# A transformer layer on one core: the norm weights and conv taps in one load, a second queue for x, an earlier weight tile, and the rows of x worked on by halves

## The chip, the core and the metric

One NeuronCore of a Trainium2 chip runs the whole kernel. The metric is the device time of one execution in microseconds, the median of several runs. Engines are named as in the profile: PE is TensorE (PEld its weight loads), DVE is VectorE, ACT is ScalarE, POOL is GpSimd, SP is SyncE, which here only issues DMAs.

## The reference, cut to what matters

One layer for 256 tokens of width 1024, all in float32: an RMS norm of `x`, a projection by `w_in`, three branches (block attention with 8 heads, a gated delta rule with 8 heads after a short causal convolution, attention to a memory of 256 rows), a gated mix of the three, and a product-key expert layer that gathers 16 experts for each of 8 heads and each token. The change touches the beginning only:

```python
h = rms_norm(x, attn_norm_g)
proj = h @ w_in
moba_qkv, dn_qkv, b_raw, a_raw, z, mem_q, gate_raw = jnp.split(proj, offsets, axis=-1)
...
mem_h = rms_norm(mem, mem_norm_g)
mem_k, mem_v = jnp.split(mem_h @ w_mem_kv, 2, axis=-1)
```

`b_raw` and `a_raw`, 8 columns each, are the "gate columns"; the first product that needs all of `h` otherwise is the value part of `moba_qkv` (1024 columns).

## The kernel before, in words

Every engine runs its own list of instructions in the order in which its block is written, and waits on semaphores; nothing reorders them. Only SP issues loads before the expert layer.

**Opening loads (SP, L503 to L517).** The two chunks of `x` (128 rows each, `xin`), the identity (`cst[:, 0:P]`), nine small loads that stack the conv taps and the norm weights as 127 rows of 128 numbers in `rows_sb` (one load for each weight), then three tiles of `w_in` (128x1024, in `raw`), then `load_rest`: the gate columns `wba_t`, the memory, two key tables and the rest of the constants. Later tiles follow as their places come free.

**Norm and turn.** ACT squares the first chunk and DVE the second (L610, L1133); DVE forms the variance, ACT the root, DVE the reciprocal, and DVE multiplies each chunk by it (`scale_in`, L1142). PE turns the stacked rows once (L1732), so that every norm weight becomes a column `cols`, and then turns `xin` block by block (`turn_in`, L1745): one call turns four 128x128 blocks of one chunk, half of its 1024 columns. The order is in `TURNS`: first half of both chunks, then second half of both. DVE multiplies each turned half by the norm weight on its way out of PSUM (`turned_in`, L1151) into `hraw`. PE keeps itself busy with products of zeros meanwhile (`idle_products`, L1726).

**Splitting in two.** Every float32 matrix is used as a sum of two rounded parts. ACT makes the high part (`high` for a weight tile, L626; L720 for `hraw`), and POOL or DVE the low part, the difference (`low`, L1039 on POOL and L1124 on DVE; L1164 for `hraw`). A product is then three matmuls, high by high, high by low, low by high (L1768 to L1770). A weight tile counts as ready when its low part is made (`lo_ready`); the halves of h when `s_hlo` has grown.

**First products.** `gate_rows` multiplies `hraw` itself by the gate columns (L1758, 8 blocks times 2 chunks, half of the depth at each call). `values("mv", k, ...)` adds the contribution of block k of `w_in`'s value columns, 12 matmuls of 128x512. The order on PE before is: `gate_rows(0)`, values 0 and 1, `gate_rows(1)`, the key tables, values 2, the turns of the memory, values 3 to 7, and then the tiles of the first heads. Everything later (heads, memory attention, branches, expert layer) follows in a fixed order.

Of the kernel before, what the change touches and what calls it, by code (L numbers as in the profile page):

```python
# [115 lines left out]
def hybrid_layer(nc, cst_d, where, x_d, mem_d, rows, w_in, in_tiles, a_log, dt_bias, ffn_g, w_kv, kv_tiles, branch_tiles, w_out,  # L116
                 w_q, keys1, keys2, peer_uv, out_d):
    with ExitStack() as ctx:
# [273 lines left out]
        pair_bank = (0, 1, 0, 1, 4, 5, 4, 5)  # L392
        TURNS = ((0, 4), (2, 5), (1, 6), (3, 7), (5, 6), (7, 7), (6, 5), (4, 4))
# [107 lines left out]
        def _(sp):  # L501
            for c in range(NC):
                sp.dma_start(xin[:, c, :], x_d[c * P:(c + 1) * P, :]).then_inc(s_x, 16)  # L503
            sp.dma_start(cst[:, 0:P], cst_d[:, 0:P]).then_inc(s_cst, 16)
            for first, src in rows:
                sp.dma_start(rows_sb[first:first + src.shape[0], :], src).then_inc(s_rows, 16)
# [96 lines left out]
        def _(act):  # L603
# [9 lines left out]

            for n in ("gate0", "gate1", "z_kept", "att_kept", "dn_kept"):
                act.sem_inc(names[n].sem, 1)
# [101 lines left out]
            for half in range(2):  # L717
                high("mv", 0, half)
                act.wait_ge(d_hT, 2 * half + 2)
                act.activation(hT[:, 0, 4 * half:4 * half + 4], hraw[:, 4 * half:4 * half + 4], ACT.Copy).then_inc(s_hhi, 1)  # L720
            high("mv", 0, 2)
            norm_in(1)
# [7 lines left out]
            act.wait_ge(s_cst, 32)  # L730
# [19 lines left out]
            act.wait_ge(s_hlo, 3)  # L750
# [284 lines left out]
        def _(pool):  # L1035
# [28 lines left out]
            pool.wait_ge(s_hlo, 1)  # L1064
# [50 lines left out]
        def _(dve):  # L1115
# [10 lines left out]
            def scale_in(g):  # L1126

                half2 = slice(g * NC, (g + 1) * NC)
                if g:
                    dve.wait_ge(a_sq, 3)  # L1130
                else:
                    dve.wait_ge(s_x, 16 * NC)
                    dve.tensor_tensor_reduce(out=hraw[:, 0:4, :].rearrange("p k t -> p (k t)"), in0=xin[:, 1, :], in1=xin[:, 1, :], scale=1.0,  # L1133
                                             scalar=0.0, op0=ALU.mult, op1=ALU.add, accum_out=ss4[:, 1:2]).then_inc(d_sq, 1)
                    dve.wait_ge(d_sq, 1)
                    dve.wait_ge(a_sq, 1)
                dve.tensor_scalar(var4[:, half2], ss4[:, half2], 1.0 / D, EPS, ALU.mult, ALU.add).then_inc(d_var, 1)
                dve.wait_ge(a_std, g + 1)
                dve.reciprocal(rstd4[:, half2], var4[:, half2]).then_inc(d_rstd, 1)
                dve.wait_ge(d_rstd, g + 1)  # L1140
                for s in range(g * NC, (g + 1) * NC):
                    dve.tensor_scalar(xin[:, s, :], xin[:, s, :], rstd4[:, s:s + 1], None, ALU.mult).then_inc(d_xn, 1)  # L1142
# [11 lines left out]

            scale_in(0)
            dve.wait_ge(p_cols, 1)
# [21 lines left out]
            dve.wait_ge(s_hhi, 3)  # L1178
            dve.tensor_tensor(memhT[:, 1], memraw, memhT[:, 0], ALU.subtract).then_inc(s_hlo, 1)
            dve.wait_ge(s_cst, 32)  # L1180
# [537 lines left out]
        def _(pe):  # L1718
# [11 lines left out]
            pe.wait_ge(s_cst, 16)  # L1730
            pe.wait_ge(s_rows, 16 * len(rows))
            pe.transpose(ps[:, 0, 0:R_FFN + KT], rows_sb[0:R_FFN + KT, :], ident[0:R_FFN + KT, 0:R_FFN + KT]).then_inc(p_cols, 1)  # L1732

            def turn_in(n):

                b, bank = TURNS[n]
                s, half = b // 2, b % 2
                pe.wait_ge(d_xn, s + 1)
# [23 lines left out]

            gate_rows(0)
# [213 lines left out]
            values("mv", 0, range(4), x2)  # L1977
            values("mv", 1, range(4), x2)
# [4 lines left out]
            ins.then_inc(p_keys, 1)  # L1983
            values("mv", 2, range(4), x2)
# [3 lines left out]
            pe.wait_ge(s_hlo, 2)  # L1988
# [4 lines left out]
            pe.wait_ge(s_hlo, 3)  # L1993
# [212 lines left out]
_INS = ["x", "mem", "attn_norm_g", "mem_norm_g", "ffn_norm_g", "w_in", "moba_q_norm_g", "moba_k_norm_g", "dn_conv_w",  # L2206
        "dn_a_log", "dn_dt_bias", "dn_out_norm_g", "w_mem_kv", "mem_q_norm_g", "mem_k_norm_g", "w_out",
"peer_keys1", "peer_keys2"]
# [47 lines left out]
```

## Time and profile before

| | us |
|---|---|
| median of 3 runs (lowest to highest) | 1186.2 (1184.67 to 1188.0) |
| the profiled execution, its own time | 1186.95 |
| its span, from the first to the last instruction | 1185.1 |
| busy tenths in the first of 40 equal slices (about 30 us): PE, DVE, ACT, POOL | 8, 6, 4, 2 |
| mean granted TensorE clock over the span | 0.994 |

The profiled execution takes 1.85 us more than its span, for what lies ahead of the first instruction and behind the last. All times in rows are counted from the start of the span.

### The profile page before, as it was taken

Reading aid. Unit: us, or ns where it says so; the run is one execution under the profiler, and the core shown is the slowest. Engines: PE = TensorE matmul, PEld = TensorE weight load, DVE = VectorE, ACT = ScalarE, POOL = GpSimd, SP = SyncE. Lnnn points to the kernel's source line nnn. Section 1 sums busy time; section 2 is a strip of 40 time slices with the busy share of each in tenths; the row PEclk is TensorE's granted clock in tenths of the full one; section 3 lists DMA queues with packets and bytes.
Section 4 is the critical chain, followed back from the end, with each engine's and each line's share of the span. In section 5 each row is a group of like instructions: output and inputs, shape, how many; then the busy total and the mean of one; then the engine's idle time right before and its main releaser. Section 6 shows DMA issues by size and latency. Waiting matters only on the chain.

```text
span 1185.1 us, 16870 instructions
## 1 busy us (share of the span) xinstructions
PE 1068.4 (90%) x5195; PEld 732.7 (62%) x5195; DVE 771.6 (65%) x1791; ACT 522.9 (44%) x1050; POOL 502.9 (42%) x405
## 2 busy tenths in 40 slices
PE   8989999999999999998989788888888888887787
PEld 6869999999999999964535334343343343332232
DVE  6647666666655665637687666676667666766655
ACT  4656666666668876413333223223232233132221
POOL 2366877666872000005534433333334333333442
PEclk9999999999999999999999999999999999999999
DMA  8433333333333455868999999999999999999998
GB/s 293 145 131 132 108 124 106 124 119 129 124 125 107 164 174 178 329 275 354 422 421 421 421 421 423 420 422 423 421 422 412 422 421 422 421 422 421 421 420 332
DMA packets 61162, 355.28 MB, mean 300 GB/s; under 512 B 7999, under 2 KB 8510, under 8 KB 27198
## 3 DMA queue, kind: packets, MB, share of 16 engines
q0 software_dynamic: 36864, 268.45, 54.6%
q1 hardware_dynamic: 24254, 86.27, 20.5%
q8 instruction: 24, 0.39, 0.1%
q14 instruction: 20, 0.16, 0.0%
HBM read 353.65 MB, written 1.05 MB: 299 GB/s over the span
## 4 chain that ended last, share of the span: by engine, by line
PE 52%; DMA 31%; issue 7%; ACT 5%; DVE 3%; POOL 1%; DVEq 0%; SPq 0%; POOLq 0%; ACTq 0%
DMA top<-peer_uv_dram,route 17%; DMA front<-peer_uv_dram,route 12%; PE ps L2118 11%; PE ps L1768 9%; PE ps L1769 9%; PE ps L1770 9%; PE ps L2066 2%; PE ps L1928 2%; PE ps L1948 2%; ACT top L954 1%; PE ps L2081 1%; ACT L950 1%; ACT L943 1%; PE ps L1907 1%; PE ps L2027 1%
## 5 line engine op out<-in xcount | busy, mean ns | idle before, releaser
L2118 PE MATMUL ps<-top 128*128 128x512 f32 x640 | 302.3, 611 | 80.9 <-ACT top L954 80.6
L1515 DVE CUSTOM_DVE_ANT_0 top<-top,scratch 128x1024 f32<-128x1024 f32 x161 | 196.8, 1224 | 115.8 <-DMA top<-peer_uv_dram,route 115.8
L1086 POOL DMA_INDIRECT top<-peer_uv_dram,route x161 | 166.5, 1034 | 245.1 <-PE ps L2118 238.4
L2118 PEld LDWEIGHTS ps<-top 128*128 128x128 f32 x640 | 115.8, 191 | 239.5 <-ACT top L954 123.7
L1768 PE MATMUL ps<-split 128*128 128x256 f32 (+1 forms) x744 | 230.6, 310 | 3.9 <-POOL split L1039 2.6
L1039 POOL TENSOR_TENSOR split<-front,split 128x1024 fp32r<-128x1024 f32 x77 | 184.5, 2409 | 89.0 <-ACT split L626 61.7
L1770 PE MATMUL ps<-split 128*128 128x256 f32 (+1 forms) x744 | 215.7, 290 | 0.0
L1769 PE MATMUL ps<-split 128*128 128x256 f32 (+1 forms) x744 | 215.7, 290 | 0.0
L954 ACT ACTIVATE top<-cst,route 128x128 f32<-128x128 f32 x252 | 87.4, 393 | 255.4 <-DVE route L1523 251.5
L1086 POOL DMA_INDIRECT front<-peer_uv_dram,route x62 | 61.4, 990 | 264.2 <-DVE route L1641 165.4
L626 ACT ACTIVATE split<-front 128x1024 fp32r<-128x1024 f32 x123 | 128.2, 1056 | 95.3 <-PE ps L1770 69.1
L1768 PEld LDWEIGHTS ps<-split 128*128 128x128 f32 x744 | 142.0, 191 | 8.6 <-POOL split L1039 4.0
L1769 PEld LDWEIGHTS ps<-split 128*128 128x128 f32 x744 | 142.2, 191 | 2.3
L1770 PEld LDWEIGHTS ps<-split 128*128 128x128 f32 x744 | 141.6, 190 | 2.2
L2118 PE MATMUL ps<-front,top 128*128 128x512 f32 x248 | 120.6, 609 | 20.9 <-ACT top L954 20.9
L950 ACT ACTIVATE route<-route 128x2 f32<-128x2 f32 x126 | 25.6, 203 | 172.5 <-DVE route L1515 172.4
L1515 DVE CUSTOM_DVE_ANT_0 front<-front,scratch 128x1024 f32<-128x1024 f32 x62 | 75.8, 1223 | 38.7 <-DMA front<-peer_uv_dram,route 38.7
L2118 PEld LDWEIGHTS ps<-front,top 128*128 128x128 f32 x248 | 45.3, 192 | 78.9 <-issue 45.3
L1124 DVE TENSOR_TENSOR split<-front,split 128x1024 fp32r<-128x1024 f32 x46 | 56.2, 1222 | 29.0 <-ACT split L626 24.7
L2081 PEld LDWEIGHTS ps<-scratch,branch_part 128*128 128x128 f32 x288 | 50.3, 190 | 39.7 <-issue 37.8
L2081 PE MATMUL ps<-scratch,branch_part 128*128 128x256 f32 (+1 forms) x288 | 69.2, 356 | 0.0
L2118 PE MATMUL ps<-scratch,top 128*128 128x512 f32 x124 | 58.3, 592 | 0.0
(347 smaller groups left out, 1646.0 us busy)
## 6 DMA issues: line engine op xcount, KB each, us to landing
front<-in_tiles_dram SPq DMA_DIRECT2D x79, 512.0 KB, 3.2
front<-branch_tiles_dram SPq DMA_DIRECT2D x24, 512.0 KB, 3.8
front<-kv_tiles_dram SPq DMA_DIRECT2D x8, 512.0 KB, 3.2
top<-in_w_out_dram SPq DMA_DIRECT2D x8, 512.0 KB, 5.7
front<-in_w_in_dram SPq DMA_DIRECT2D x6, 512.0 KB, 5.9
front<-in_w_mem_kv_dram SPq DMA_DIRECT2D x6, 512.0 KB, 3.7
rest<-peer_w_q_by_head_dram SPq DMA_DIRECT2D x3, 1024.0 KB, 8.8
gate_part<-peer_w_q_by_head_dram SPq DMA_DIRECT2D x3, 1024.0 KB, 14.5
```

The costliest lines, as they stand in the source:

```text
L626: act.activation(halves[slot(kind, i)][:, 0], raw[slot(kind, i)], ACT.Copy).then_inc(hi_ready, 1)
L950: act.activation(gelu[c][:, a:b], acts[c][:, a:b], ACT.Gelu_apprx_tanh).then_inc(names["gelu"].sem, 1)
L954: act.activation(diag[:, k % 8, :], ident, ACT.Copy, scale=coef[c][:, k:k + 1]).then_inc(names["diag"].sem, 1)
L1039: pool.tensor_tensor(halves[slot(kind, i)][:, 1], raw[slot(kind, i)], halves[slot(kind, i)][:, 0], ALU.subtract).then_inc(lo_ready, 1)
L1086: pool.indirect_dma_start(rows_uv[at], None, peer_uv, bass.IndirectOffsetOnAxis(ap=idx[c][:, k:k + 1], axis=0)).then_inc(s_row[at], 16)
L1124: dve.tensor_tensor(halves[slot(kind, i)][:, 1], raw[slot(kind, i)], halves[slot(kind, i)][:, 0], ALU.subtract).then_inc(lo_ready, 1)
L1515: dve.tensor_tensor_reduce(out=row, in0=row, in1=h2[:, c, :], scale=1.0, scalar=0.0, op0=ALU.mult, op1=ALU.add, accum_out=acts[c][:, k:k + ...
L1768: pe.matmul(dst, lhs[0], rhs[0], start=first, stop=False)
L1769: pe.matmul(dst, lhs[0], rhs[1], start=False, stop=False)
L1770: return pe.matmul(dst, lhs[1], rhs[0], start=False, stop=last)
L2081: ins = pe.matmul(ps[:, 6 + i, a:b], wq[par][:, k, i * P:(i + 1) * P], h2T[:, k, a:b], start=(k == 0), stop=(k == KT - 1))
L2118: ins = pe.matmul(ps[:, 2 * c + half, :], diag[:, k % 8, :], rows_uv[row_slot(n, k)][:, D + half * 512:D + (half + 1) * 512], start=False, ...
```

## The change

Five things are edited, all at the beginning of the program.

1. The norm weights and conv taps are stacked on the host into one table of 127 rows (`rows_dram`), and one load brings it, where there were nine.
2. The second chunk of `x` is loaded from ACT's queue, ahead of ACT's first instruction; the first stays on SP. With 1, the three tiles of `w_in` stand 4th on SP's queue, where they stood 13th, and all later loads move up with them.
3. DVE scales, PE turns and DVE takes out the first halves (512 columns) of both chunks before the second halves are scaled. The high and low parts of h are made in three pieces of 2, 2 and 4 blocks (`HALVED`) instead of 4 and 4.
4. ACT makes the high part of weight tile 1 before it waits for h, not between the two pieces of h; POOL's low part of tile 1 waits for two pieces of h as PE's values 2 does, and PE's values 0 for one.
5. `gate_rows(0)` comes after values 0. The products of zeros are split: one ahead of the first two turns, two ahead of the next two.

```diff
-            for c in range(NC):
-                sp.dma_start(xin[:, c, :], x_d[c * P:(c + 1) * P, :]).then_inc(s_x, 16)
-            sp.dma_start(cst[:, 0:P], cst_d[:, 0:P]).then_inc(s_cst, 16)
-            for first, src in rows:
-                sp.dma_start(rows_sb[first:first + src.shape[0], :], src).then_inc(s_rows, 16)
+            sp.dma_start(xin[:, 0, :], x_d[0:P, :]).then_inc(s_x, 16)
+            sp.dma_start(cst[:, 0:P], cst_d[:, 0:P]).then_inc(s_rows, 16)
+            sp.dma_start(rows_sb[0:R_FFN + KT, :], rows).then_inc(s_rows, 16)
...
+            act.dma_start(xin[:, 1, :], x_d[P:T, :]).then_inc(s_x, 16)
...
-            for half in range(2):
-                high("mv", 0, half)
-                act.wait_ge(d_hT, 2 * half + 2)
-                act.activation(hT[:, 0, 4 * half:4 * half + 4], hraw[:, 4 * half:4 * half + 4], ACT.Copy).then_inc(s_hhi, 1)
+            high("mv", 0, 0)
+            high("mv", 0, 1)
+            act.wait_ge(d_hT, 2)
+            for a, b in HALVED[:2]:
+                act.activation(hT[:, 0, a:b], hraw[:, a:b], ACT.Copy).then_inc(s_hhi, 1)
             high("mv", 0, 2)
+            act.wait_ge(d_hT, 4)
+            for a, b in HALVED[2:]:
+                act.activation(hT[:, 0, a:b], hraw[:, a:b], ACT.Copy).then_inc(s_hhi, 1)
...
             scale_in(0)
+            scaled_in(0, 0, D // 2)
...
-            for n in range(4):
+            for n in range(2):
                 turned_in(n)
-            for half in range(2):
-                dve.wait_ge(s_hhi, half + 1)
-                dve.tensor_tensor(hT[:, 1, 4 * half:4 * half + 4], hraw[:, 4 * half:4 * half + 4], hT[:, 0, 4 * half:4 * half + 4],
-                                  ALU.subtract).then_inc(s_hlo, 1)
+            scaled_in(0, D // 2, D)
+            for n in range(2):
+                low_rows(n)
+            for n in range(2, 4):
+                turned_in(n)
+            low_rows(2)
             scale_in(1)
+            scaled_in(1, 0, D)
...
-            pe.wait_ge(s_cst, 16)
-            pe.wait_ge(s_rows, 16 * len(rows))
+            pe.wait_ge(s_rows, 32)
...
+            idle_products(1)
+            for n in range(2):
+                turn_in(n)
             idle_products(2)
-            for n in range(4):
+            for n in range(2, 4):
                 turn_in(n)
...
-            gate_rows(0)
...
             values("mv", 0, range(4), x2)
+            gate_rows(0)
             values("mv", 1, range(4), x2)
```

On PE, at the beginning of its list, before (L1726 products of zeros, L1732 the turn of the stacked rows, L1745 turns of x, L1758 gate columns, L1768 to L1770 values 0):

```order
L1726 MATMUL ps<-gate_part 128x512 x4
L1732 MATMUL ps<-cst,scratch 128x127
L1726 MATMUL ps<-gate_part 128x512 x2
L1745 MATMUL ps<-cst,scratch 128x128 x16
L1758 MATMUL ps<-wba,scratch 128x16 x8
L1768 MATMUL ps<-split 128x512
L1769 MATMUL ps<-split 128x512
L1770 MATMUL ps<-split 128x512
```

and at the same place now, where the same instructions stand 16 or 17 lines further down in the file:

```order
L1743 MATMUL ps<-gate_part 128x512 x4
L1748 MATMUL ps<-cst,scratch 128x127
L1743 MATMUL ps<-gate_part 128x512
L1761 MATMUL ps<-cst,scratch 128x128 x8
L1743 MATMUL ps<-gate_part 128x512 x2
L1761 MATMUL ps<-cst,scratch 128x128 x8
L1785 MATMUL ps<-split 128x512
L1786 MATMUL ps<-split 128x512
L1787 MATMUL ps<-split 128x512
```

The 16 turns are in two groups of 8 with two products of zeros between them, and the eight products with the gate columns have left the place ahead of values 0 for the place behind its twelve matmuls.

On DVE, from the reciprocal to the low part of h, before (L1142 scales a chunk, L1157 and L1158 copy the columns of norm weights, L1151 takes a turned half out, L1164 makes a low part of h):

```order
L1139 RECIPROCAL small<-small 128x2 [waits a_std]
L1142 TENSOR_SCALAR scratch<-scratch,small 128x1024 [waits d_rstd]
L1142 TENSOR_SCALAR scratch<-scratch,small 128x1024
L1157 COPY small<-ps 128x8 [waits p_cols]
L1158 COPY small<-ps 128x119
L1151 TENSOR_TENSOR scratch<-ps,small 128x4x128 [waits p_tr,d_cols]
L1151 TENSOR_TENSOR scratch<-ps,small 128x4x128 [waits p_tr] x3
L1164 TENSOR_TENSOR split<-scratch,split 128x1024 [waits s_hhi] x2
```

and now:

```order
L1143 RECIPROCAL small<-small 128x2 [waits a_std]
L1149 TENSOR_SCALAR scratch<-scratch,small 128x512 [waits d_rstd]
L1149 TENSOR_SCALAR scratch<-scratch,small 128x512
L1171 COPY small<-ps 128x8 [waits p_cols]
L1172 COPY small<-ps 128x119
L1158 TENSOR_TENSOR scratch<-ps,small 128x4x128 [waits p_tr,d_cols]
L1158 TENSOR_TENSOR scratch<-ps,small 128x4x128 [waits p_tr]
L1149 TENSOR_SCALAR scratch<-scratch,small 128x512 x2
L1166 TENSOR_TENSOR split<-scratch,split 128x512 [waits s_hhi] x2
L1158 TENSOR_TENSOR scratch<-ps,small 128x4x128 [waits p_tr] x2
L1166 TENSOR_TENSOR split<-scratch,split 128x1024 [waits s_hhi]
```

Two scalings of 512 columns have moved to a place behind the first two turned halves, and the first two low parts stand ahead of the last two turned halves.

## Rows read from the trace of the kernel before

**Rows 1.** The profile's page, busy time of PE, and the chain's shares by engine.

```profile
PE 1068.4 (90%) x5195; PEld 732.7 (62%) x5195; DVE 771.6 (65%) x1791; ACT 522.9 (44%) x1050; POOL 502.9 (42%) x405
PE 52%; DMA 31%; issue 7%; ACT 5%; DVE 3%; POOL 1%; DVEq 0%; SPq 0%; POOLq 0%; ACTq 0%
```

**Rows 2.** Chain that ended last, 0 to 100 us: start, length, what.

```profile
6.54 6.05 DMA wba<-in_w_in_dram
12.73 1.95 PE ps L1758 x16
14.68 0.62 PE ps L1768
...
21.81 1.69 PE ps L1758 x16
...
23.76 0.23 PE ps L1768
...
26.52 1.75 PE ps L1745 x16
```

**Rows 3.** Busy time by stretches; last columns: granted clock, DMA share, GB/s.

```profile
core 0: us, PE busy (x) PEld busy (x) DVE busy (x) ACT busy (x) POOL busy (x), PEclk, DMA share, GB/s
5.00:6.00 1.00, 1.00 (x4) 0.38 (x2) 0.47 (x1) 0.47 (x1) 0.00 (x0) 1.00 0.21 56
10.78:12.73 1.95, 0.00 (x1) 0.03 (x1) 1.95 (x4) 1.83 (x2) 1.64 (x1) 1.00 1.12 356
14.50:17.91 3.41, 3.41 (x10) 2.74 (x10) 2.89 (x2) 2.60 (x5) 3.41 (x2) 0.50 0.86 342
```

**Rows 4.** Timeline of SP's and ACT's beginning: start, length, instruction, idle before it.

```profile
2.13 0.43 SPq L506 DMA_DIRECT2D scratch<-in_dn_conv_w_dram  x1
5.20 1.30 SPq L525 DMA_DIRECT2D front<-in_w_in_dram  x3
5.53 1.06 ACT L610 ACTIVATE scratch<-scratch 128x1024 f32<-128x1024 f32 x1 [2.95 <-DMA scratch<-in_x_dram]
8.91 1.06 ACT L626 ACTIVATE split<-front 128x1024 fp32r<-128x1024 f32 x1 [1.71 <-DMA front<-in_w_in_dram]
10.90 1.06 ACT L720 ACTIVATE split<-scratch 128x1024 fp32r<-128x1024 f32 x1 [0.93 <-DVE scratch L1151]
```

**Rows 5.** Timeline of PE, 0 to 15 us.

```profile
1.43 5.09 PE L1726 MATMUL ps<-gate_part 128*128 128x512 f32 x8 [1.43 <-POOL gate_part L1062]
7.01 0.30 PE L1732 MATMUL ps<-cst,scratch 127*128 127x127 f32 x1 [0.49 <-DMA scratch<-in_ffn_norm_g_dram]
7.15 1.88 PE L1726 MATMUL ps<-gate_part 128*128 128x512 f32 x4
8.87 1.91 PE L1745 MATMUL ps<-cst,scratch 128*128 128x128 f32 x16
```

**Rows 6.** Timeline of DVE, 0 to 62 us.

```profile
7.43 1.41 DVE L1142 TENSOR_SCALAR scratch<-scratch,small 128x1024 f32<-128x1024 f32 x2
...
9.58 2.48 DVE L1151 TENSOR_TENSOR scratch<-ps,small 128x512 f32<-128x512 f32 x4 [0.47 <-PE ps L1745]
...
17.54 1.75 DVE L1137 TENSOR_SCALAR small<-small 128x2 f32<-128x2 f32 x1 [0.52 <-ACT scratch L610]
...
24.14 1.21 DVE L1124 TENSOR_TENSOR split<-front,split 128x1024 fp32r<-128x1024 f32 x1
```

**Rows 7.** Timeline of POOL, 0 to 62 us.

```profile
10.06 2.36 POOL L1039 TENSOR_TENSOR split<-front,split 128x1024 fp32r<-128x1024 f32 x1 [8.68 <-ACT split L626]
13.57 5.69 POOL L1039 TENSOR_TENSOR split<-front,split 128x1024 fp32r<-128x1024 f32 x2 [1.16 <-DVE split L1164]
```

**Rows 8.** DMA packets from 4.9 to 5.1 us, and their share of 16 engines' time.

```profile
DMA packets 138, 0.06 MB, mean 290 GB/s; under 512 B 32, under 2 KB 137, under 8 KB 138
q1 hardware_dynamic: 138, 0.06, 102.6%
```

More of the change, by code:

```diff
@@ L392, in hybrid_layer @@
         pair_bank = (0, 1, 0, 1, 4, 5, 4, 5)
+        HALVED = ((0, 2), (2, 4), (4, 8))
         TURNS = ((0, 4), (2, 5), (1, 6), (3, 7), (5, 6), (7, 7), (6, 5), (4, 4))
@@ L729, in _ @@
             act.wait_ge(d_cols, 1)
-            act.wait_ge(s_cst, 32)
+            act.wait_ge(s_cst, 16)
             act.activation(ones_r[:, :], ones, ACT.Copy)
@@ L749, in _ @@
             high("lead", 0, 4)
-            act.wait_ge(s_hlo, 3)
+            act.wait_ge(s_hlo, len(HALVED) + 1)
             evacuate_conv(0, ("lead", 0), 1)
@@ L1063, in _ @@
             low("mv", 0, 0)
-            pool.wait_ge(s_hlo, 1)
+            pool.wait_ge(s_hlo, 2)
             low("mv", 0, 1)
@@ L1140, in scale_in, with scaled_in @@
                 dve.wait_ge(d_rstd, g + 1)
+            def scaled_in(g, a, b):
                 for s in range(g * NC, (g + 1) * NC):
-                    dve.tensor_scalar(xin[:, s, :], xin[:, s, :], rstd4[:, s:s + 1], None, ALU.mult).then_inc(d_xn, 1)
+                    dve.tensor_scalar(xin[:, s, a:b], xin[:, s, a:b], rstd4[:, s:s + 1], None, ALU.mult).then_inc(d_xn, 1)
             def turned_in(n):
@@ L1153, in turned_in, with low_rows @@
                                   cols[:, gain:gain + 4, None].to_broadcast([P, 4, P]), ALU.mult).then_inc(d_hT, 1)
+            def low_rows(n):
+                a, b = HALVED[n]
+                dve.wait_ge(s_hhi, n + 1)
+                dve.tensor_tensor(hT[:, 1, a:b], hraw[:, a:b], hT[:, 0, a:b], ALU.subtract).then_inc(s_hlo, 1)
             scale_in(0)
+            scaled_in(0, 0, D // 2)
             dve.wait_ge(p_cols, 1)
@@ L1177, in _ @@
             low("mv", 0, 7)
-            dve.wait_ge(s_hhi, 3)
+            dve.wait_ge(s_hhi, len(HALVED) + 1)
             dve.tensor_tensor(memhT[:, 1], memraw, memhT[:, 0], ALU.subtract).then_inc(s_hlo, 1)
-            dve.wait_ge(s_cst, 32)
+            dve.wait_ge(s_cst, 16)
             for table in (cos, sin):
@@ L1737, in turn_in @@
                 s, half = b // 2, b % 2
-                pe.wait_ge(d_xn, s + 1)
+                pe.wait_ge(d_xn, n + 1 if s < NC else s + 3)
                 if bank == 4 and n > 3:
@@ L1983, in _ @@
             ins.then_inc(p_keys, 1)
+            pe.wait_ge(s_hlo, 2)
             values("mv", 2, range(4), x2)
@@ L1987, in _ @@
             values("mv", 3, range(4), x2)
-            pe.wait_ge(s_hlo, 2)
+            pe.wait_ge(s_hlo, len(HALVED))
             for k in range(4, 8):
@@ L1992, in _ @@
             pe.wait_ge(d_hT, 8)
-            pe.wait_ge(s_hlo, 3)
+            pe.wait_ge(s_hlo, len(HALVED) + 1)
             pe.wait_ge(dv_kept, 2)
@@ L2203, in _ @@
             last_body(PHEADS - 1)
-_INS = ["x", "mem", "attn_norm_g", "mem_norm_g", "ffn_norm_g", "w_in", "moba_q_norm_g", "moba_k_norm_g", "dn_conv_w",
-        "dn_a_log", "dn_dt_bias", "dn_out_norm_g", "w_mem_kv", "mem_q_norm_g", "mem_k_norm_g", "w_out",
-"peer_keys1", "peer_keys2"]
+_INS = ["x", "mem", "ffn_norm_g", "w_in", "dn_a_log", "dn_dt_bias", "w_mem_kv", "w_out", "peer_keys1", "peer_keys2"]
+_ROWS = ["dn_conv_w", "attn_norm_g", "mem_norm_g", "moba_q_norm_g", "moba_k_norm_g", "dn_out_norm_g", "mem_q_norm_g", "mem_k_norm_g",
+         "ffn_norm_g"]
 def kernel(**inputs):
@@ L2242 @@
     out = nc.dram_tensor("out_dram", (1, T, D), F32, kind="ExternalOutput").ap()
-    def as_rows(name):
-        return d[name].rearrange("o (r c) -> (o r) c", c=P)
-    rows = [(R_CONV, d["dn_conv_w"].rearrange("o j (r c) -> (o j r) c", c=P)), (R_ATTN, as_rows("attn_norm_g")),
-            (R_MEM, as_rows("mem_norm_g")), (R_MQ, as_rows("moba_q_norm_g")), (R_MK, as_rows("moba_k_norm_g")),
-            (R_DN, as_rows("dn_out_norm_g")), (R_CQ, as_rows("mem_q_norm_g")), (R_CK, as_rows("mem_k_norm_g")),
-            (R_FFN, as_rows("ffn_norm_g"))]
+    by_row = [np.asarray(inputs[name]).reshape(-1, P) for name in _ROWS]
+    table = np.ascontiguousarray(np.concatenate(by_row))
+    arrays["rows_dram"] = table
+    rows = nc.dram_tensor("rows_dram", table.shape, F32, kind="ExternalInput").ap()
     hybrid_layer(nc, cst, where, d["x"][0], d["mem"][0], rows, d["w_in"][0], in_tiles, d["dn_a_log"][0], d["dn_dt_bias"][0],
```

## The prediction

> **What bounds the kernel now.** I read the page first: PE is busy 90% of the span, and the chain that ended last is 52% PE and 31% DMA [rows 1]. The reader is to see that no load of the opening is a large share of anything: the change can only move the moment from which the fixed order after it runs. So the second view is the chain of waits over the first 100 us [rows 2]. It goes along SP's loads in the order of issue to the load of the gate columns (issued at 6.54, there after 6.05), then through `gate_rows(0)` from 12.73 to 14.68, and from 14.68 to the turn of the memory at 26.52 it stays on PE without a gap. From there to the end of the value columns nothing else comes into it, and the stages after it hang on PE and on what PE has released. A shift of the point at 26.52 is therefore my measure of the change; I let it pass to the end in full, since loads of later tiles are issued when earlier tiles are used up, and shift along.
>
> The third view is the table by stretches [rows 3]. It shows two things in the chain's piece up to 26.52 that the shares hide. From 10.78 to 12.73 PE does nothing. And from 14.50 to 17.91, after that gap and after the small products of `gate_rows(0)`, the granted clock is 0.50, which is 1.2 instead of 2.4 GHz. Its price: values 0 and 1 are 24 matmuls from 14.68 to 21.81, 7.13 us; values 2 are 12 of the same from 23.76 to 26.52, 2.76 us, so 24 of them 5.52 at full clock [rows 2]. The fall costs 1.61 us.
>
> **The change part by part.** What PE has to do between the start of values 0 and 26.52 is 11.84 us before (26.52 less 14.68). Now `gate_rows(0)` is in it as well, which adds 1.95, and if the clock holds, 1.61 go: 12.18 us. What remains is to find when values 0 can start. They need the low part of weight tile 0 (POOL) and the first piece of h (DVE), and no longer the gate columns, whose wait of 1.95 us is gone.
>
> *x and the queues.* Both engines start on x at 5.53 [rows 4]. The bytes ahead of that moment are the same with two queues, and the DMA engines already move 342 to 356 GB/s where they have work [rows 3], so I take 0. Bounds: 0.45 earlier (one issue of 0.43 saved [rows 4]) and 0.4 later (table and rows, 131 KB, running beside x's second chunk at 342 GB/s). ACT's own issue is hidden: ACT waits 2.95 us for x anyway [rows 4].
>
> *The nine loads as one.* SP's issue slots from the first small load (2.13) to the first tile (5.20) were 3.07 us for nine loads [rows 4]; one remains (0.43), so that everything behind moves up by 2.64 plus the 0.46 of the x chunk that has left, about 3.1. The DMA engines were nearly empty meanwhile: 56 GB/s from 5 to 6 us [rows 3]. How fast one load of 127 rows arrives, no row shows. Low bound: spread over all 16 engines it is 65 KB, 0.2 us at 342 GB/s. High bound: all 127 packets one after the other on one engine. In the stretch in which nearly only packets of 512 bytes and smaller move, 138 packets take 1.026 x 16 x 0.2 = 3.28 us, 24 ns each [rows 8]; 127 of them are 3.05 us. I take the high bound. All other loads of rows here have 128, 96, 8, 2 or 1 of them, and 16 divides these or is divided by them; 127 has no divisor to share it out by.
>
> The Trainium skill says the same with a rule ("DMA: Bandwidth & Descriptors", section "Why a DMA increments its semaphore by 16 and not by 1"): a load is split over the largest number of engines up to 16 that divides its outer dimension, and it gives 127 partitions as an example for a single engine. By this rule the sum is the one below; without it the low bound would be as good, and the sum 1184.3. No row here shows a load of 127 rows.
>
> *What the single engine delays.* Its share of x is through at about 5.0 (only 56 GB/s moved after that [rows 3]), the table takes 0.2, the rows 3.05: 8.2. The turn of the rows on PE then comes at 8.3 where it was at 7.01 [rows 5]. One product of zeros is half of 1.88, 0.94: the first turns start at 9.3. Eight turns are half of 1.91, and DVE began 0.71 behind the first of them (8.87 and 9.58 [rows 5, 6]): 10.0, and two halves taken out at 0.62 each make 11.3. Before, this point was 10.85 [rows 6], with ACT at 10.90 behind it [rows 4]. Tile 0 of `w_in` stands behind the rows on that engine: 524 KB at 342 GB/s are 1.5, so 9.7. It was there at 8.91 [rows 4]. Its high part takes 1.06, POOL's low part 2.36 [rows 4, 7]: POOL works from 10.85 to 13.2.
>
> *The scaling that has moved.* DVE wants to scale the second halves at 11.3, in the middle of that. What happens then the rows show: a TENSOR_SCALAR of 2 columns that starts at 17.54 takes 1.75 and ends at 19.29, just when POOL's pair ends (13.57 + 5.69 = 19.26) [rows 6, 7]. So the scaling waits for POOL until 13.2. Before, it lay at 7.43, ahead of POOL's first work. The two take half of 1.41, 0.7: 13.9. ACT's high parts of h are ready by then (two weight tiles and two pieces of 0.55 from 9.7: 13.0). The first low part is half of 1.21 [rows 6], 0.65 with its overhead: 14.6.
>
> *Start and sum.* Values 0 start at 14.65; 14.65 + 12.18 = 26.83 against 26.52: 0.3 later. From the profiled execution's 1186.95, which lies 0.75 above the median but within the runs shown, this is 1187.25; against the median I say 1186.5. In words: values 0 start where they started before; `gate_rows(0)`, 1.95, now lies behind that point rather than ahead of it, and the full clock gives back 1.6 of it.
>
> *Edits at nothing.* The high part of tile 1 ahead of h: POOL's low part of tile 1 waits for h now as before, and PE needs it only after values 0 and `gate_rows(0)`, 4.7 us later; POOL's 2.4 lies inside. Without that cover it would be up to 2.4. The memory's scaling and turns come behind the same low parts on DVE, and PE asks for them at 26.8; by the times above DVE is done near 23. Tile 3 stands behind the gate columns, the memory and the constants, which now begin 3.1 earlier, against 3.05 more on one engine.
>
> **The rivals.**
>
> *The rows arrive spread (0.19).* Then rows are there before the zeros end at 6.52 [rows 5], tile 0 at 5.53 + 655 KB / 342 GB/s = 7.45, POOL runs from 8.6 to 11.0, DVE has taken out two halves by 9.9, waits for POOL until 11.0, and values 0 start at 12.4: 12.4 + 12.18 = 24.6, which is 1.9 earlier: 1184.3. For it speaks that the table's 128 rows of equal size do so; against it the number 127.
>
> *The clock falls all the same (0.22).* PE has two new gaps: 6.5 to 8.3, and from the end of the second zeros (10.3 + 1.9 = 12.2) to the turn of the second halves at 13.6. The gap that preceded the fall was 1.95 and was followed by small products, these are 1.8 and 1.4 with products of zeros between, hence less likely than not. It costs 1.6: 1188.1.
>
> *Slower beyond the bound (0.06).* One mechanism: a packet of the rows costs more than 24 ns when a single engine has to take them one by one. Everything from the turn of the rows to values 0 hangs behind the 127. At 0.3% of the time, 3.56 us, beyond which a measurement of this kernel tells a change from none, the packet would have to cost 24 + (3.56 - 0.3) / 127 = 50 ns, or 37 ns if the clock falls too. At 60 ns it would be 1191. Against it: the 24 ns are counted with 16 engines at work at once.
>
> *Faster beyond the bound (0.06).* The rows arrive spread, x comes 0.45 earlier, and DVE scales without waiting for POOL (1.1): 1.9 + 1.55 = 3.5, 1182.7 or less.
>
> *The forecast as worked out* keeps 0.47.
>
> **How the numbers follow.** Likeliest 1186.5. Its own range is 1185.3 to 1187.7, for the landing of tile 0 and x by half a microsecond either way and the runs' own scatter. The range that leaves out the two outer cases takes in 1184.3 and 1188.1 and some scatter: 1183.4 to 1188.9. Faster by over 0.3%: 0.06, slower 0.06, the rest within.
>
> **What the profile after would show.** Right: the turn of the rows on PE near 8.3, waiting for the load of the rows; a scaling of 512 columns on DVE that takes over 1.5 us or starts late beside POOL's first low part; values 0 between 14 and 15.3 with a granted clock of 1.00; the turn of the memory between 26 and 27.5. Wrong: the turn of the rows at 6.6 and POOL's first low part before 9 (rows spread); a stretch of 0.50 after 9 us (clock); the scaling in 0.4 us beside POOL (no wait between them). If the turn of the memory has moved by one amount and the end by another, the passing on of the shift is the step that failed.

## The result and the profile after

| | before | after |
|---|---|---|
| median of 22 runs each (lowest to highest), us | 1186.42 (1184.38 to 1188.18) | 1187.7 (1187.2 to 1190.16) |
| ratio of after to before, 95% interval | | 1.0014 (1.0008 to 1.0019) |
| profiled execution, us | 1186.95 | 1189.1 |
| its span, us | 1185.1 | 1187.3 |

The kernel is slower by 0.14%. That is within the 0.3% that the prediction took as no change, to which it gave 0.88, so the forecast came out. The time lies 1.2 us above the likeliest value of 1186.5, though, at the upper edge of the range given for it alone, and the interval excludes a tie: the small loss is real. The 22 times after lie in two groups, 16 from 1187.2 to 1188.1 and 6 from 1189.1 to 1190.2, and the profiled execution belongs to the upper one.

The chain of waits of the changed kernel, its first pieces (start, length, what), answers to [rows 2]:

```profile
1.67 7.73 DMA scratch<-rows_dram
9.40 0.04 issue
9.45 0.33 PE ps L1748
9.77 0.86 PE ps L1743 x2
10.63 0.45 PE ps L1761 x4
11.18 1.29 DVE scratch L1158 x2
12.47 2.09 DVE scratch L1149
14.60 1.09 PE ps L1761 x8
15.70 0.41 PE ps L1785
...
18.64 1.69 PE ps L1777 x16
```

The first link is now the one load of 127 rows: issued at 1.67, there 7.73 later. After it come the turn of the rows, the first halves taken out, the scaling of the second halves, their turns, and values 0. The gate columns' load is gone from the chain. PE's timeline, to be read beside [rows 5] (the timelines list each product of zeros and each product with the gate columns as two records, so x8 at the beginning are four products):

```profile
1.44 5.92 PE L1743 MATMUL ps<-gate_part 128*128 128x512 f32 x8 [1.44 <-POOL gate_part L1066]
9.45 0.33 PE L1748 MATMUL ps<-cst,scratch 127*128 127x127 f32 x1 [2.09 <-DMA scratch<-rows_dram]
...
10.47 1.04 PE L1761 MATMUL ps<-cst,scratch 128*128 128x128 f32 x8
11.34 1.88 PE L1743 MATMUL ps<-gate_part 128*128 128x512 f32 x4
14.60 1.09 PE L1761 MATMUL ps<-cst,scratch 128*128 128x128 f32 x8 [1.38 <-DVE scratch L1149]
15.64 0.47 PE L1785 MATMUL ps<-split 128*128 128x512 f32 x1
...
18.48 1.85 PE L1777 MATMUL ps<-wba,scratch 128*128 128x16 f32 x16
...
27.77 1.91 PE L1761 MATMUL ps<-cst,scratch 128*128 128x128 f32 x16
```

PE waits 2.09 us for the rows, which before were there after a wait of 0.49, and 1.38 us for the scaling of the second halves. The turn of the memory, my measure of the change, comes at 27.77 in the timeline, where the kernel before has it 1.41 earlier:

```profile
26.36 1.91 PE L1745 MATMUL ps<-cst,scratch 128*128 128x128 f32 x16
```

At the start of the first head's tile it is 44.24 against 42.87, 1.37. The shift carries on. What remains of the 2.2 us by which the two spans differ arose later: from the turn of the memory to the end it is 1158.7 before and 1159.5 after. Two executions of the same changed kernel differ nearly as much in that stretch (1159.5 and 1158.9), and over all kernels below it lies between 1158.0 and 1159.2, while the turn of the memory itself goes from 23.86 to 33.27.

DVE's timeline, beside [rows 6], and behind it POOL's, beside [rows 7]:

```profile
7.43 0.88 DVE L1149 TENSOR_SCALAR scratch<-scratch,small 128x512 f32<-128x512 f32 x2
...
11.18 1.29 DVE L1158 TENSOR_TENSOR scratch<-ps,small 128x512 f32<-128x512 f32 x2 [1.01 <-PE ps L1761]
12.38 2.56 DVE L1149 TENSOR_SCALAR scratch<-scratch,small 128x512 f32<-128x512 f32 x2
14.87 1.28 DVE L1166 TENSOR_TENSOR split<-scratch,split 128x512 fp32r<-128x512 f32 x2
```

```profile
11.91 2.35 POOL L1043 TENSOR_TENSOR split<-front,split 128x1024 fp32r<-128x1024 f32 x1 [10.53 <-ACT split L626]
```

The same two scalings of 512 columns take 0.88 us at 7.43, when POOL rests, and 2.56 at 12.38, when POOL makes its first low part (11.91 to 14.26). The chain names only DVE there; it does not show that the scaling ends behind POOL. POOL in turn waits for the first weight tile, which ACT has at 10.77, where it was 8.91 before [rows 4]:

```profile
10.77 1.06 ACT L626 ACTIVATE split<-front 128x1024 fp32r<-128x1024 f32 x1 [3.57 <-DMA front<-in_w_in_dram]
```

So in this execution the late tile, by way of POOL, decides when values 0 can start, more than the late turn of the rows. Now SP's timeline, beside [rows 4]; the row of 4.00 is the first of the three tile issues by itself:

```profile
1.67 0.33 SPq L505 DMA_DIRECT2D scratch<-rows_dram  x1
2.11 4.95 SPq L524 DMA_DIRECT2D front<-in_w_in_dram  x3
2.11 4.00 SPq L524 DMA_DIRECT2D front<-in_w_in_dram  x1
7.11 0.43 SPq L509 DMA_DIRECT2D wba<-in_w_in_dram  x1
```

The three issues of weight tiles, which took 1.30 before, take 4.95: the first of them alone lasts from 2.11 to 6.11, behind the load of the rows. What the DMA engines do at the end of that time, packets from 5.95 to 6.45 us and their share of 16 engines' time:

```profile
DMA packets 21, 0.01 MB, mean 22 GB/s; under 512 B 0, under 2 KB 21, under 8 KB 21
q1 hardware_dynamic: 21, 0.01, 7.1%
```

21 packets of the rows in 0.5 us are 23.8 ns each, and 7.1% is little more than one sixteenth: one engine works and fifteen have nothing. In the next stretch, from 6 to 8, the tiles' packets begin, and the 16 engines are busy 0.63 of the time at 134 GB/s. The other stretch shows the granted clock at 1.00, 2.4 GHz, for the work from values 0 to the turn of the memory:

```profile
core 0: us, PE busy (x) PEld busy (x) DVE busy (x) ACT busy (x) POOL busy (x), PEclk, DMA share, GB/s
6.00:8.00 2.00, 1.36 (x4) 0.29 (x2) 1.66 (x6) 0.87 (x3) 0.00 (x0) 1.00 0.63 134
15.64:27.77 12.13, 12.13 (x72) 10.54 (x71) 8.63 (x12) 5.46 (x8) 5.74 (x2) 1.00 0.86 316
```

### The profile page after: what moved, and what is told of

It reads as the page before. It is cut to its first block, busy times and chain, and to the rows that moved or that the text cites. A ratio compares the mean times of both kernels' runs of the same rounds, so it can differ in the third digit from the quotient of the medians.

```text
span 1187.3 us, 16870 instructions
## 1 busy us (share of the span) xinstructions
PE 1069.1 (90%) x5197; PEld 731.9 (62%) x5197; DVE 773.5 (65%) x1794; ACT 523.0 (44%) x1051; POOL 501.6 (42%) x405
## 4 chain that ended last, share of the span: by engine, by line
PE 51%; DMA 30%; issue 7%; DVE 5%; ACT 5%; DVEq 0%; POOL 0%; POOLq 0%; ACTq 0%; SPq 0%
DMA top<-peer_uv_dram,route 17%; DMA front<-peer_uv_dram,route 12%; PE ps L2137 10%; PE ps L1785 9%; PE ps L1786 9%; PE ps L1787 9%; PE ps L1945 2%; PE ps L1965 2%; ACT top L958 1%; PE ps L2085 1%; PE ps L2100 1%; ACT L954 1%; DMA scratch<-rows_dram 1%; ACT L947 1%; PE ps L1924 1%
```

## The experiments

My theory was: the load of 127 rows goes through one engine and costs all that the merged load and the halves could give. Rivals: the loss comes from the scaling that waits for POOL; from the later gate columns; from the second queue; or the scatter of the clock hides everything. Each kernel's ratio is to the kernel before on the same chip.

**One row more.** The table is padded with a row of zeros to 128 rows; nothing else differs from the changed kernel.

```diff
-            sp.dma_start(rows_sb[0:R_FFN + KT, :], rows).then_inc(s_rows, 16)
+            sp.dma_start(rows_sb[:, :], rows).then_inc(s_rows, 16)
...
-    table = np.ascontiguousarray(np.concatenate(by_row))
+    table = np.ascontiguousarray(np.concatenate(by_row + [np.zeros((1, P), np.float32)]))
```

> The changed kernel with the table of norm weights and taps padded to 128 rows by a row of zeros, nothing else. Theory 1 (the 127 rows go one by one through one DMA engine, and SP's next issue and all first tiles stand behind them): the turn of the rows on PE near 6.6 instead of 9.45, SP's issue of the three tiles in about 1.3 instead of 4.95, values 0 near 12.4 instead of 15.64, the turn of the memory near 24.6 instead of 27.8, median about 3 below the changed kernel, near 1184.5. Theory 2 (the load is covered; what costs is the moved scaling behind POOL and the later gate columns): the turn of the rows moves, values 0 stay within 0.5 of 15.6, median near 1187.5.

Measured: 1185.0 (11 runs, 1184.32 to 1185.67), ratio 0.9988 (0.9979 to 0.9997). PE's timeline of this kernel:

```profile
7.62 0.27 PE L1748 MATMUL ps<-cst,scratch 127*128 127x127 f32 x1
...
12.58 0.47 PE L1785 MATMUL ps<-split 128*128 128x512 f32 x1
...
24.68 1.91 PE L1761 MATMUL ps<-cst,scratch 128*128 128x128 f32 x16
```

The wait ahead of the turn of the rows is gone (its row has no bracket), values 0 start 3.06 earlier than in the changed kernel, the memory's turn 3.09, and the median is 2.7 lower. SP's three tile issues are back at 1.32, and ACT has the first tile at 7.69 instead of 10.77. The train of small packets is gone; from 5.95 to 6.45, the same half microsecond as above, no packet under 2 KB moves:

```profile
DMA packets 47, 0.19 MB, mean 385 GB/s; under 512 B 0, under 2 KB 0, under 8 KB 47
```

The turn of the rows comes 1.0 later than expected, behind products of zeros that took 6.35 us and not 5.09 as before; it is off the path here. A load larger by 512 bytes makes the kernel faster: the number of rows is the cause, not the bytes.

**The load alone, with 127 and with 128 rows.** Into the kernel before goes only the merged load; order, halves and queues stay.

```diff
-            sp.dma_start(cst[:, 0:P], cst_d[:, 0:P]).then_inc(s_cst, 16)
-            for first, src in rows:
-                sp.dma_start(rows_sb[first:first + src.shape[0], :], src).then_inc(s_rows, 16)
+            sp.dma_start(cst[:, 0:P], cst_d[:, 0:P]).then_inc(s_rows, 16)
+            sp.dma_start(rows_sb[0:R_FFN + KT, :], rows).then_inc(s_rows, 16)
...
```

(In the second kernel the last line is `sp.dma_start(rows_sb[:, :], rows)` and the table is padded as above.)

> The kernel before with one part of the change alone: the one load of 127 rows in place of the nine (and the identity counted on the same semaphore). Theory 1: the turn of the rows near 9.4 instead of 7.01, SP's first tile issue blocked for some 4 us, values 0 near 15.5 instead of 14.7, the time 1 or more above the kernel before. Theory 2: no more than 0.5 from the next run, which has 128 rows.

> The kernel before with one load of 128 rows (a row of zeros added) in place of the nine. Theory 1: the turn of the rows near 6.6, the gate columns there 2 to 3 earlier than 12.59, values 0 one to three earlier than 14.68, median 1184 to 1185.5, and 2 or more below the run with 127 rows. Theory 2: the same as the run with 127 rows.

Measured: with 127 rows 1187.84 (11 runs, 1186.6 to 1192.76), ratio 1.0019 (1.0008 to 1.0030); with 128 rows 1185.82 (11 runs, 1184.01 to 1187.94), ratio 0.9993 (0.9984 to 1.0002). So the single engine costs 2.0 us without the other edits too. Rows of the kernel with 127, PE's timeline and a stretch:

```profile
9.30 0.33 PE L1730 MATMUL ps<-cst,scratch 127*128 127x127 f32 x1 [1.79 <-DMA scratch<-rows_dram]
...
13.92 1.93 PE L1756 MATMUL ps<-wba,scratch 128*128 128x16 f32 x16 [0.83 <-DMA wba<-in_w_in_dram]
```

```profile
16.49:19.91 3.42, 3.42 (x10) 2.64 (x9) 3.14 (x2) 2.81 (x5) 3.42 (x2) 0.50 0.95 401
```

Here the granted clock fell to 0.50 after the gap of 0.83 ahead of the gate columns, as it does in the kernel before after its gap of 1.95. With 128 rows that gap is 1.14, and the profiled execution held 1.00:

```profile
11.93 1.93 PE L1756 MATMUL ps<-wba,scratch 128*128 128x16 f32 x16 [1.14 <-DMA wba<-in_w_in_dram]
```

That execution came to the turn of the memory at 24.01, 2.35 earlier than the profiled one of before, and took 1184.99. Only 0.80 of the 2.35 is the earlier load (the gate columns start at 11.93 and not at 12.73); the other 1.55 is the clock, which fell in the profiled execution of before and not in this one. The columns were expected 2 to 3 earlier: they were issued 2.50 earlier, at 4.04, but landed only 0.80 earlier. The median is above the expected 1184 to 1185.5, too: six of the 11 runs took 1185.8 to 1187.9, and the reason had to be looked for (below).

**127 rows in two loads.** 96 rows and 31 rows, nothing padded.

```diff
-            sp.dma_start(rows_sb[0:R_FFN + KT, :], rows).then_inc(s_rows, 16)
+            for a, b in ((0, 96), (96, R_FFN + KT)):
+                sp.dma_start(rows_sb[a:b, :], rows[a:b, :]).then_inc(s_rows, 16)
...
-            pe.wait_ge(s_rows, 32)
+            pe.wait_ge(s_rows, 48)
```

> The changed kernel with the 127 rows brought by two loads, 96 rows and 31 rows (31 has no divisor either). Theory 1 (time on a single engine goes with the number of its packets): a train of 31 packets instead of 127, 0.7 instead of 3.0, so tile 0 about 2.3 earlier than in the changed kernel (copied near 8.4), values 0 at 12.6 to 13.2, median within 0.7 of the run with 128 rows, 1185 to 1185.7. Rival (any load that 16 does not divide costs its full 4 us, by the blocked issue): the second load blocks SP as the one of 127 did, values 0 near 15.5, median near 1187.5.

Measured: 1185.37 (12 runs, 1184.89 to 1185.81), ratio 0.9991 (0.9982 to 0.9999). The turn of the rows is at 6.93, values 0 at 12.93, the memory's turn at 25.03, and the three tile issues take 1.30. Nearly all of the padding's gain is there, with the 127 rows of the changed kernel. 31 rows did not hold SP up.

**No wait for POOL.** The scaling of the second halves goes back to a place ahead of POOL's work, with 128 rows and with 127.

```diff
             scaled_in(0, 0, D // 2)
+            scaled_in(0, D // 2, D)
...
-            scaled_in(0, D // 2, D)
             for n in range(2):
                 low_rows(n)
```

> As the run with 128 rows, and DVE scales the second halves directly behind the first ones, ahead of the columns and the first two halves taken out. If the scaling waits for POOL's low part of tile 0 (theory 1's second part): the scaling of 4 halves is over near 9.2, values 0 about 1.0 earlier than in the run with 128 rows, near 11.4, median near 1183.5. If it does not wait, or if another wait takes its place: values 0 within 0.3 of that run and the median the same.

> The changed kernel with its 127 rows, and DVE scales the second halves directly behind the first ones. In the changed kernel the first of the two moved scalings took about 2.1 beside POOL's low part of tile 0. If that wait is worth something by itself: scaling over near 9.2, the turns of the second halves near 12.5 instead of 14.6, values 0 near 15.0 instead of 15.64 (the first low part of h then waits for POOL in its place), time 0.6 below the changed kernel. Rival (the wait only moves to the low part): values 0 within 0.2 of 15.64, same time.

Measured with 128 rows: 1186.5 (11 runs, 1183.96 to 1188.34), ratio 1.0002 (0.9993 to 1.0012); with 127: 1187.5 (12 runs, 1186.77 to 1189.05), ratio 1.0009 (1.0000 to 1.0018). DVE's timeline of the first, and of the second:

```profile
7.81 1.68 DVE L1149 TENSOR_SCALAR scratch<-scratch,small 128x512 f32<-128x512 f32 x4
...
11.76 1.35 DVE L1166 TENSOR_TENSOR split<-scratch,split 128x512 fp32r<-128x512 f32 x2 [0.70 <-ACT split L721]
```

```profile
13.42 1.75 DVE L1166 TENSOR_TENSOR split<-scratch,split 128x512 fp32r<-128x512 f32 x2 [1.17 <-ACT split L721]
```

All four scalings together take 1.68 with 128 rows and 1.67 with 127, so the wait for POOL is gone. In its place the low part of h waits for ACT's high part of it. With 127 rows ACT first makes the high part of weight tile 1 (at 11.81, its piece of h at 12.78); with 128 ACT itself waits 0.33 for the halves that DVE takes out, which now come behind two more scalings. With 128 rows values 0 start at 12.62 against 12.58, though the first tile was 0.77 later in this execution (8.46 against 7.69). With 127 they start at 14.67 against 15.64, of which 0.25 may be the tile (10.52 against 10.77). The times follow less clearly: the median is 0.2 lower, the ratio 1.0009 against 1.0014, with intervals that overlap. So the wait for POOL is worth up to 1 us at values 0 beside the late tile. It is not the main reason for the loss: without it the kernel with 127 rows is still no faster than before, while one row more is worth 2.7. A second profiled execution of the first kernel was to show where its runs between 1186.3 and 1188.3 lose their time; nothing is edited.

> The run with 128 rows and the early scaling once more, one look: its 11 times lie from 1184.0 to 1184.9 and from 1186.3 to 1188.3. If the clock separates them: a look of the upper group shows a stretch of 3.4 at a granted clock of 0.50 between 8 and 40. If not, its opening is like the first look's (turn of the memory 24.73) and the time is lost later, or x and the tiles arrive later.

It took 1185.02, with values 0 at 12.29, the memory's turn at 24.40 and the clock at 1.00: an execution between the groups, which tells nothing of the upper one. It does tell two other things. With x and the first tile there as in the run with 128 rows (5.63 and 7.67, against 5.70 and 7.69), values 0 start 0.29 earlier, so there the early scaling wins little. And two executions of one kernel can have the first tile 0.79 apart (7.67 and 8.46): a smaller difference between two single traces shows nothing.

**Gate columns back in front.** One row more as above, and `gate_rows(0)` again ahead of values 0.

```diff
+            gate_rows(0)
+
             def product(dst, lhs, rhs, first, last):
...
             values("mv", 0, range(4), x2)
-            gate_rows(0)
             values("mv", 1, range(4), x2)
```

> The run with 128 rows, but the first half of the gate columns ahead of values 0 again, as before the change. Theory 1: with the early loads the gate columns are there before the second turns end, so their 1.95 only changes place: values 0 near 14.6, turn of the memory within 0.4 of 24.7, same time as the run with 128 rows (1185.0), unless the clock falls, which adds 1.6. Rival (the later gate columns are what gains): turn of the memory 1 to 2 later, time 1 to 2 more.

Measured: 1184.7 (12 runs, 1184.38 to 1186.91), ratio 0.9990 (0.9982 to 0.9999). The gate columns run at 12.16, values 0 at 13.86, the memory's turn at 24.11: 0.57 earlier than in the run with 128 rows, where 0.4 either way was expected (the second turns, ahead of the edit, are already 0.31 earlier in this execution). With the loads moved up, the gate columns are there in time, and their later place is worth nothing.

**Both chunks of x on SP.** One row more, and ACT's queue without a load.

```diff
-            sp.dma_start(xin[:, 0, :], x_d[0:P, :]).then_inc(s_x, 16)
+            for c in range(NC):
+                sp.dma_start(xin[:, c, :], x_d[c * P:(c + 1) * P, :]).then_inc(s_x, 16)
...
-            act.dma_start(xin[:, 1, :], x_d[P:T, :]).then_inc(s_x, 16)
```

> The run with 128 rows, but both chunks of x on SP's queue as before the change. If the second queue only saves issue time: x is used within 0.2 of the same moment, tile 0 up to 0.5 later, values 0 within 0.4 of 12.6, time within 0.5 of the run with 128 rows. Rival (the second queue brings x or the tiles clearly earlier): values 0 more than 0.8 later.

Measured: 1185.46 (12 runs, 1184.94 to 1185.92), ratio 0.9992 (0.9984 to 1.0001). x is used at 5.63, against 5.70 with two queues; the first tile is there at 8.06 against 7.69, values 0 at 12.94 against 12.58. The second queue does not bring x earlier. It saves SP one issue (the tiles are issued at 2.20 instead of 2.68), and in these two executions the first tile comes 0.37 earlier; the medians differ by 0.46, with ratios whose intervals overlap. Neither is clear of the scatter. The Trainium skill says as much ("DMA: Bandwidth & Descriptors", section "Issuing engines are not separate DMA queues"): initiating loads from several engines saves only the time of the initiating itself. The trace agrees.

**Products of zeros in the gap.** The merged load of 128 rows in the kernel before, and one call of `idle_products` ahead of the gate columns, where PE waited.

```diff
+            idle_products(1)
             gate_rows(0)
```

> The kernel before with one load of 128 rows, and one product of zeros ahead of the first half of the gate columns, where PE waited 1.14 for them in the run without it. Theory (that run's times, 1184.0 to 1187.9, are scattered because the clock falls in some executions after this gap, as it did in the kernel before): no time above 1186.3, median 1184.3 to 1185.0, turn of the memory within 0.3 of 24.0, granted clock 1.00 up to it. Rival (the scatter comes from later stages): the same scatter, median within 0.4 of 1185.8.

Measured: 1184.53 (11 runs, 1183.72 to 1186.18), ratio 0.9981 (0.9972 to 0.9990), the lowest median and ratio of all (the kernel before, though, has a higher median on this chip, 1187.26, than on the two others, 1186.28 and 1186.57). PE's timeline of this kernel:

```profile
10.88 1.02 PE L1725 MATMUL ps<-gate_part 128*128 128x512 f32 x2
11.73 1.87 PE L1756 MATMUL ps<-wba,scratch 128*128 128x16 f32 x16
```

The products end where the gate columns begin; the bracket that stood there is gone. For each run the mean granted clock of the whole execution is recorded as well. Of the 11 runs without the zeros, five have 0.994, and these are 1185.82 to 1187.94; the six with 0.996 or 0.997 have a median of 1184.6. With the zeros no run is below 0.995, and the median is nearly the same, 1184.5. This fits the clock as the reason for that kernel's scatter. It is not shown: a mean over the span also holds falls far behind the opening (the profiled execution with 127 rows has 0.996, and the fall of its stretch above), and no execution of that kernel with 0.994 has a trace.

**The rows on ACT's queue.** 127 rows, issued by ACT behind the second chunk of x, so that SP is not held up; one profiled execution.

```diff
-            sp.dma_start(rows_sb[0:R_FFN + KT, :], rows).then_inc(s_rows, 16)
...
             act.dma_start(xin[:, 1, :], x_d[P:T, :]).then_inc(s_x, 16)
+            act.dma_start(rows_sb[0:R_FFN + KT, :], rows).then_inc(s_rows, 16)
```

> The changed kernel with the load of 127 rows on ACT's queue, behind x's second chunk, instead of SP's. Theory 1 (one engine takes the 127 packets, whichever queue they come by, and takes packets of the two queues in turn): SP's issues are no longer blocked (three tiles in 1.3), tile 0 arrives before 9, but each packet of the rows now waits for one of 4 KB on that engine, so the turn of the rows comes later than 9.45, at 15 or more, and the time is 5 or more above the changed kernel. Rival (ACT's queue is served first, or on another engine): turn of the rows at or before 9.0, time below the changed kernel.

Measured: 1193.77. PE's timeline and one stretch:

```profile
13.91 0.48 PE L1748 MATMUL ps<-cst,scratch 127*128 127x127 f32 x1 [6.51 <-DMA cst<-constants_dram]
```

```profile
14.00:15.00 1.00, 1.00 (x2) 0.52 (x3) 0.36 (x2) 0.00 (x0) 0.00 (x0) 0.50 1.09 455
```

The tile issues take 1.57 and the copy of the first tile starts at 8.34: SP is free. But the rows come at 13.9 instead of 9.4 (15 or more was expected). (The bracket names the identity's load; rows and identity count on one semaphore.) The DMA packets from 6 to 8 us by queue, q10 being ACT's, tell why:

```profile
q1 hardware_dynamic: 235, 0.82, 102.1%
q10 hardware_dynamic: 14, 0.01, 1.3%
```

Alone, the rows moved 21 packets in half a microsecond; beside SP's tiles, no longer held back, 14 in two. After the wait of 6.51 the clock is at 0.50 up to 19.68, values 0 start at 21.15, and the memory's turn is at 33.27. The blocked SP of the changed kernel was, in its way, a protection for the rows.

**The changed kernel once more**, unedited, to see where its two groups of times part.

> The changed kernel once more, one look. Its 22 times lie in two groups, 16 from 1187.2 to 1188.1 and 6 from 1189.1 to 1190.2; the profiled execution was of the upper one, with the clock at 1.00 throughout the opening. If what separates the groups lies in the opening (landing of the rows and tiles): in a look of the lower group values 0 start up to 1.0 earlier than 15.64 and the rest is as long. If it lies later: values 0 within 0.3 of 15.64 and the stretch from the turn of the memory to the end is shorter by as much as the time.

1188.74, between the groups; turn of the rows at 9.17, values 0 at 15.88, memory's turn at 28.00, clock 1.00. The opening is that of the first profile, 0.2 later, and the stretch behind it is 0.6 shorter. That points behind the opening, but no execution of the lower group has a trace: the groups stay unexplained.

## Why the prediction came out, and by how much its steps were off

*The load of the rows.* The high bound was the right choice: one engine, 23.8 ns for a packet against 24 from [rows 8], and the rows' turn waits for it. The Trainium skill's rule that the prediction weighed ("DMA: Bandwidth & Descriptors", section "Why a DMA increments its semaphore by 16 and not by 1") holds here: the 127 rows took 7.1% of the time of 16 engines, little more than one engine's share, and with 128 rows that train was gone. The first step that failed in size is "the table takes 0.2, the rows 3.05: 8.2". In the packets' records the rows' unbroken train runs from 5.9 to 8.8, and the load counts as landed at 9.4; the sum had it begin at 5.2 and end at 8.2, and left nothing between the last packet and the landing. So the turn of the rows came at 9.45, not 8.3.

*What stands behind it.* This is the term that decided. The first tile, put at 9.7, was there at 10.77, for the same reason and for another that the prediction did not see: SP itself was held up 4.0 us in one issue, so the tiles were not merely behind the rows on one engine of sixteen, they were late on all. POOL's first low part began at 11.91 (10.85 predicted), and the whole sum moved with it: values 0 at 15.64 instead of 14.65.

*The scaling.* Right: DVE waits for POOL, until about 14.3, when POOL's low part ends (13.2 plus the shift). Its price was put at 1.1 in the "faster" rival, in which the rows arrive spread; there, with 128 rows, the early scaling gave 0.3 at values 0, since another wait stands in the same place, the one for ACT's high part of h. With 127 rows and the late tile it gave 0.97 at values 0 and less in the time.

*From values 0 to the turn of the memory.* 12.18 predicted, 12.13 measured, at full clock. The clock's rival did not come true in the profile, although its 1188.1 lies nearer to the median than the likeliest 1186.5: a right number for the wrong reason.

*x and the queues.* Costed at 0, and x is used at 5.52 as before.

*The passing on to the end.* Borne out as far as single traces go. Over 14 profiled executions the turn of the memory goes from 23.86 to 33.27, and what follows it stays within 1158.0 to 1159.5. By the two profiles alone the end moved 2.2 and the turn of the memory 1.41, a difference that the sign at the end of the prediction would have counted against it; but two executions of the changed kernel differ by 0.6 in that stretch. The +1.28 in the median is no second proof of the 1.41: both profiled executions lie in the upper half of their kernel's times, and the one of before has the fall of the clock, which not every execution need have.

*The sum.* So the term at fault is the landing of the rows, and of the first tile behind them: +1.4 at the turn of the memory instead of +0.3. Of the signs that the prediction named, the wait for the rows, the slow scaling beside POOL and the clock of 1.00 were there, but values 0 (15.64, not 14 to 15.3) and the turn of the memory (27.77, not 26 to 27.5) lay outside their bands. The mechanism was right and the size of its deciding term was not; the forecast of no change came out all the same because 0.3% is 3.56 us, wide enough to hold an error of 1.1. One weakness more lies in the reference point. The prediction set the kernel's regained clock, 1.61, against the fall in the profiled execution of before, whose mean clock is 0.994. Of 83 further executions of before, timed beside the experiments, 25 have 0.994 or less (median 1187.2) and 58 more (median 1186.0). If the fall at 14.50 to 17.91 is what makes the 25, most executions have nothing to regain; this was not shown, and the mean clock is a poor mark of it (0.996 in the execution with 127 rows that had the same fall).

*The spread rival.* Made true by one row of zeros, its arithmetic held: values 0 predicted at 12.4 and measured at 12.58, the memory's turn 24.6 and 24.68, the time 1184.3 and 1185.0. Only its turn of the rows, ahead of the end of the zeros at 6.52, came later (7.62), off the path.

Taken together: the merged load alone is worth 0.5 in the median when its rows can be shared out (1185.82 against 1186.28 on the same chip, an interval that includes no change) and 0.8 at the gate columns; with 127 rows it loses 1.6. The second queue cannot be told from nothing, and the later gate columns bring nothing. The other four edits together cannot be told from no change either: with 128 rows the kernel with them has 1185.0 and the one without them 1185.82, with ratios whose intervals overlap, and in the two profiled executions, both at full clock, the turn of the memory is later with them (24.68 against 24.01). Halving, the earlier high part of tile 1 and the splitting of the zeros were not tried each by itself. The best version tried is the kernel before with one load of 128 rows and one more call of zeros, 0.9981 (0.9972 to 0.9990); the changed kernel with 128 rows and the gate columns in front, 0.9990 (0.9982 to 0.9999), cannot be told from it by these intervals. Open remain the groups of the changed kernel and the scatter of the kernel with 128 rows and early scaling.

## What to carry to other kernels

Before merging small loads, look at the number of rows of the merged one: if it can't be shared out evenly, pad it or cut it in two, since a load of few bytes on one engine is late itself and can hold up every load issued behind it on its queue. When a wait is to be removed, write down what the waiting instruction needs next and when that is there; here a wait for ACT took most of the place of the one for POOL. And before a stall is priced by one profiled execution, take a second: a fall of the clock may not be in every execution, and the mean clock of a run does not tell (0.994 and 0.996 with the same fall).

## What the runs showed of the hardware that was not expected

- A load on one engine held up the queue that issued it: the next issue on SP took 4.0 us behind 127 rows (3.39 in the kernel before with that load), while three together took 1.30 to 1.49 behind 128 rows or behind 96 and 31. Why it does is open.
- On ACT's queue, where no load stood behind it, the same load left SP's issues free (three in 1.57) and was overtaken instead: 14 packets in two microseconds against 21 in half of one, and the turn of the rows at 13.9 against 9.4.
- The length of PE's wait alone did not decide on the clock. In the kernel before with one load of 127 rows it stood at 0.50 after waits of 1.79 and 0.83; in the one with 128 rows it stayed at 1.00 after one of 1.14, and in the changed kernel after two of 2.09 and 1.38.
